# Attention phase: values as the held operand, turned probabilities of four heads streamed at once, output turned back and combined per step

## The edit

The turned probabilities of a step are kept for its four heads side by side. For each key tile TensorE holds the 64 columns of values and streams the 4 x 128 columns of the four heads; the selected sums land in the first 64 partitions of a bank, the window's in the last 64. A quarter of this work is done in each of the four head iterations, three heads after the step began, so it runs through the next step. The bank is copied to SBUF by ScalarE, turned back by TensorE (4 turnings for each step), and VectorE combines four heads with one multiplication and two additions. The penalty row and the new scratch buffers are placed in parts of the output buffer that are not yet in use, and three output tiles are kept where there were two. The scores, the masks, the exponentials and the turning of the probabilities are as before.

```diff
@@ -1156,22 +1156,24 @@
         c1 = sb("a_c1", [P, 16, 16])
         c2 = sb("a_c2", [P, 16, 16])
         bpen = sb("a_bpen", [P, 16])
-        pen = sb("a_pen", [P, S])
+        pen = T["yT"][:, 1, :]
         Sc = sb("a_S", [P, 3, KW])
-        pT = sb("a_pT", [P, 2, 11, P])
+        pT = sb("a_pT", [P, 2, 11, 4, P])
         mm = sb("a_mm", [P, 3, 2])
         nm = sb("a_nm", [P, 3, 2])
-        dn = sb("a_dn", [P, 3, 2])
-        rd = sb("a_rd", [P, 3, 2])
-        oN = sb("a_oN", [P, 2, QH, HD])
-        gsc = sb("a_gsc", [P, 3, 2])
+        dn = sb("a_dn", [P, 4, 4, 2])
+        rd = sb("a_rd", [P, 4, 2])
+        oN = sb("a_oN", [P, 3, QH, HD])
+        oT = T["yT"][:, 0, 0:BANK]
+        og = T["yT"][:, 0, BANK:S].rearrange("p (a b c) -> p a b c", b=2, c=HD)
+        gsc = sb("a_gsc", [P, 4, 2])
         PSel = pb("a_PSel", [P, 3, BANK])
         PC = pb("a_PC", [P, BANK])
         PT = pb("a_PT", [P, 2, BANK])
         POc = pb("a_POc", [P, BANK])
         PO = pb("a_PO", [P, BANK])
         q = sems(nc, ctx, "a_c a_cs a_csd a_cm a_ce a_cp a_ct a_cte a_co a_cod a_sp a_sd a_m a_e a_tp a_te a_po "
-                          "a_pod a_od a_oT a_oTe a_dve a_half")
+                          "a_ov a_oq a_pod a_od a_oN a_oNe a_dve a_half")
         block = ctx.enter_context(nc.Block())
         steps = [(i, kv) for i in range(NT) for kv in range(2)]
 
@@ -1219,10 +1221,10 @@
             def cmp_turn(s):
                 i, kv = steps[s]
                 pe.wait_ge(q["a_cp"], s + 1)
-                turned = i - 1 if kv == 0 else i
-                if turned > 0:
-
-                    pe.wait_ge(q["a_oTe"], turned)
+                if s >= 3:
+                    pe.wait_ge(q["a_pod"], s - 2)
+                if s >= 4:
+                    pe.wait_ge(q["a_oNe"], (s - 2) // 2)
                 for g in range(4):
                     last = nc.tensor.transpose(POc[0:N_CMP, g * P:(g + 1) * P], pc[:, g, :], T["ident"][:, :])
                 last.then_inc(q["a_ct"], 1)
@@ -1264,58 +1266,68 @@
                     last = nc.tensor.transpose(PT[:, at % 2, c * P:(c + 1) * P], Sc[:, u % 3, col:col + P], T["ident"][:, :])
                 last.then_inc(q["a_tp"], 1)
 
-            def values(u, kind):
-
-                i, kv, g = heads[u]
-                if kind == "s":
-                    if u:
-
-                        pe.wait_ge(q["a_pod"], u)
-                    pe.wait_ge(q["a_te"], group_base[u] + len(banks_of(i)))
+            def values(s, part):
+
+                i, kv = steps[s]
                 flat = [x for grp in banks_of(i) for x in grp]
-                V, dst = (N["vs"], 0) if kind == "s" else (N["vw"], HD)
-                mine = [(c, j) for c, (k, j, _) in enumerate(flat) if k == kind]
-                for m, (c, j) in enumerate(mine):
-                    last = nc.tensor.matmul(PO[:, dst:dst + HD], pT[:, u % 2, c, :], V[:, j, kv * HD:(kv + 1) * HD],
-                                            start=(m == 0), stop=(m == len(mine) - 1))
-                if kind == "w":
+                if part == 0 and s:
+                    pe.wait_ge(q["a_ov"], s)
+                for c in range(len(flat) * part // 4, len(flat) * (part + 1) // 4):
+                    kind, j, _ = flat[c]
+                    pe.wait_ge(q["a_te"], group_base[4 * s + 3] + c // 4 + 1)
+                    mine = [x for x, (k, _, _) in enumerate(flat) if k == kind]
+                    V, half = (N["vs"], slice(0, HD)) if kind == "s" else (N["vw"], slice(HD, P))
+                    last = nc.tensor.matmul(PO[half, :], V[:, j, kv * HD:(kv + 1) * HD], pT[:, s % 2, c, :, :],
+                                            start=(c == mine[0]), stop=(c == mine[-1]))
+                if part == 3:
                     last.then_inc(q["a_po"], 1)
+
+            def turn_values(s):
+
+                pe.wait_ge(q["a_ov"], s + 1)
+                pe.wait_ge(q["a_cte"], min(s + 3, len(steps)))
+                if s:
+                    pe.wait_ge(q["a_pod"], s)
+                if s >= 2:
+                    pe.wait_ge(q["a_oNe"], (4 * s - 5) // 8 + 1)
+                for g in range(4):
+                    last = nc.tensor.transpose(POc[:, g * P:(g + 1) * P], T["yT"][:, 0, g * P:(g + 1) * P], T["ident"][:, :])
+                last.then_inc(q["a_oq"], 1)
 
             def turn_out(i):
                 pe.wait_ge(q["a_od"], i + 1)
 
-                pe.wait_ge(q["a_cte"], min(2 * i + 3, len(steps)) - 1)
+                pe.wait_ge(q["a_cte"], min(2 * i + 4, len(steps)))
                 for p in range(4):
                     last = nc.tensor.transpose(POc[:, p * P:(p + 1) * P],
-                                               oN[:, i % 2, 2 * p:2 * p + 2, :].rearrange("p a b -> p (a b)"), T["ident"][:, :])
-                last.then_inc(q["a_oT"], 1)
+                                               oN[:, i % 3, 2 * p:2 * p + 2, :].rearrange("p a b -> p (a b)"), T["ident"][:, :])
+                last.then_inc(q["a_oN"], 1)
 
             cmp_scores(0)
             cmp_turn(0)
             cmp_out(0)
-            for u in range(-2, len(heads)):
+            for u in range(-2, len(heads) + 4):
+                s, g = u // 4, u % 4
+                more = 0 <= u and s + 1 < len(steps)
                 if u + 2 < len(heads):
                     scores(u + 2)
-                if u >= 0 and u % 4 == 0 and u // 4 + 1 < len(steps):
-                    cmp_scores(u // 4 + 1)
+                if g == 0 and more:
+                    cmp_scores(s + 1)
                 groups = len(banks_of(heads[u + 1][0])) if 0 <= u + 1 < len(heads) else 0
                 for n in range(min(2, groups)):
                     turn(u + 1, n)
-                if u >= 0:
-                    i, kv, g = heads[u]
-                    s = u // 4
-                    more = s + 1 < len(steps)
-                    if g == 2 and more:
-                        cmp_turn(s + 1)
-                    values(u, "s")
+                if g == 2 and more:
+                    cmp_turn(s + 1)
+                if 3 <= u < len(heads) + 3:
+                    values((u - 3) // 4, (u - 3) % 4)
                 for n in range(2, groups):
                     turn(u + 1, n)
-                if u >= 0:
-                    if g == 3 and more:
-                        cmp_out(s + 1)
-                    values(u, "w")
-                    if g == 0 and kv == 0 and i:
-                        turn_out(i - 1)
+                if g == 3 and more:
+                    cmp_out(s + 1)
+                if g == 3 and s >= 1:
+                    turn_values(s - 1)
+                if u % 8 == 4 and u >= 12:
+                    turn_out((u - 12) // 8)
             turn_out(NT - 1)
 
         @block.scalar
@@ -1337,47 +1349,55 @@
             def exps(u):
                 i, kv, g = heads[u]
                 b = u % 3
+                sums = dn[:, u // 4 % 4, g, :]
                 act.wait_ge(q["a_m"], u + 1)
+                if u >= 16:
+                    act.wait_ge(q["a_pod"], u // 4 - 3)
                 nc.scalar.activation(Sc[:, b, 0:(i + 1) * P], Sc[:, b, 0:(i + 1) * P], ACT.Exp, bias=nm[:, b, 0:1],
-                                     accum_out=dn[:, b, 0:1]).then_inc(q["a_e"], 1)
+                                     accum_out=sums[:, 0:1]).then_inc(q["a_e"], 1)
                 lo = S + (max(0, i - 2) - i + 2) * P
                 nc.scalar.activation(Sc[:, b, lo:KW], Sc[:, b, lo:KW], ACT.Exp, bias=nm[:, b, 1:2],
-                                     accum_out=dn[:, b, 1:2]).then_inc(q["a_e"], 1)
+                                     accum_out=sums[:, 1:2]).then_inc(q["a_e"], 1)
 
             def evacs(u):
                 i, kv, g = heads[u]
-                if u >= 2:
-
-                    act.wait_ge(q["a_po"], u - 1)
+                if u >= 8:
+                    act.wait_ge(q["a_po"], u // 4 - 1)
                 for n, grp in enumerate(banks_of(i)):
                     at = group_base[u] + n
                     act.wait_ge(q["a_tp"], at + 1)
-                    nc.scalar.activation(pT[:, u % 2, 4 * n:4 * n + len(grp), :],
+                    nc.scalar.activation(pT[:, u // 4 % 2, 4 * n:4 * n + len(grp), g, :],
                                          PT[:, at % 2, 0:len(grp) * P].rearrange("p (a b) -> p a b", b=P),
                                          ACT.Copy).then_inc(q["a_te"], 1)
 
+            def values_evac(s):
+                act.wait_ge(q["a_po"], s + 1)
+                if s:
+                    act.wait_ge(q["a_oq"], s)
+                nc.scalar.activation(oT, PO[:, :], ACT.Copy).then_inc(q["a_ov"], 1)
+
             def out_evac(i):
-                act.wait_ge(q["a_oT"], i + 1)
+                act.wait_ge(q["a_oN"], i + 1)
                 nc.scalar.activation(T["yT"][:, 4:8, i * P:(i + 1) * P], POc[:, :].rearrange("p (a b) -> p a b", b=P),
-                                     ACT.Copy).then_inc(q["a_oTe"], 1)
```

(85 more changed lines are left out.)

## The computation

```python
def nsa_mix(q, kc, vc, ks, vs, kw, vw, gate_logits, qn_g, kn_g, pe, cmp_w1, cmp_w2):
    ...
    def sel_block(args):
        ...
        s = jnp.einsum('bkgqd,bkqnld->bkgqnl', qc, kg) * scale
        kpos = ic[..., None] * SEL_BLOCK + jnp.arange(SEL_BLOCK)
        mask = kpos <= qp[None, None, :, None, None]
        p = masked_softmax(s.reshape(B, Hk, G, SEL_Q_BLOCK, -1), mask.reshape(B, Hk, 1, SEL_Q_BLOCK, -1))
        return jnp.einsum('bkgqm,bkqmd->bkgqd', p, vg.reshape(B, Hk, SEL_Q_BLOCK, -1, d).astype(f32))
    ...
    p_win = masked_softmax(s_win, win_mask)
    o_win = jnp.einsum('bkgiqr,bkird->bkgiqd', p_win, v_band.astype(f32))
    ...
    gates = jax.nn.sigmoid(gate_logits.astype(f32)).reshape(B, S, H, 3)
    o = gates[..., 0:1] * o_cmp + gates[..., 1:2] * o_sel + gates[..., 2:3] * o_win
```

## Baseline

| | |
|---|---|
| median of 3 runs | 3668.92 us |
| lowest, highest | 3636.87, 3685.48 us |
| the profiled execution: time, span | 3683.4, 3681.6 us |
| mean granted TensorE clock over the span | 0.873 |
| attention phase in the trace | about 270 to 829 us |
| busy over the whole span, PE / PEld / DVE / ACT | 3310.2 / 2786.5 / 1706.1 / 696.5 us |

### Profiler output for the unedited kernel

One profiled execution on the slowest core, in us unless ns is written; L12 is line 12 of the kernel. 1 busy time (PEld: TensorE's weight loads), 2 busy tenths in 40 slices (PEclk: granted clock), 3 DMA queues, 4 the chain that ended last, 5 costly groups with the idle time before them and its releaser, 6 DMA issues. The chain is left out here.

```text
span 3681.6 us, 56044 instructions
## 1 busy us (share of the span) xinstructions
PE 3310.2 (90%) x21393; PEld 2786.5 (76%) x21394; DVE 1706.1 (46%) x4060; ACT 696.5 (19%) x1476; POOL 342.5 (9%) x467
## 2 busy tenths in 40 slices
PE   7958999998888888798976999999999999999996
PEld 4547777773674747566446999999999999999985
DVE  3416555541545455455474444444444444434321
ACT  2113333331222222221121111111111111111000
POOL 0000000000110202011121000000011011110100
PEclk9975555568988889798987999999999999999998
DMA  2020000001000000000717999999899998888751
GB/s 109 0 55 4 1 1 1 1 1 48 1 1 18 1 18 1 18 1 1 256 46 227 299 297 302 301 295 304 281 287 294 297 305 274 280 261 262 234 156 28
DMA packets 389407, 512.34 MB, mean 139 GB/s; under 512 B 20472, under 2 KB 300696, under 8 KB 389272
## 3 DMA queue, kind: packets, MB, share of 16 engines
q1 hardware_dynamic: 368984, 441.21, 36.4%
q0 software_dynamic: 18848, 64.53, 6.7%
q10 hardware_dynamic: 1440, 4.74, 0.3%
HBM read 472.39 MB, written 38.04 MB: 139 GB/s over the span
## 5 line engine op out<-in xcount | busy, mean ns | idle before, releaser
L517 PE MATMUL x_PU<-x_hT,w 128*128 128x128 f32 (+5 forms) x8192 | 1018.4, 288 | 38.7 <-issue 38.7
L517 PEld LDWEIGHTS x_PU<-x_hT,w 128*128 128x128 f32 x8192 | 1004.8, 193 | 53.3 <-issue 46.3
L550 PE MATMUL x_PY<-x_act_T,x_w 128*128 128x128 f32 (+5 forms) x4096 | 519.4, 285 | 0.0
L550 PEld LDWEIGHTS x_PY<-x_act_T,x_w 128*128 128x128 f32 x4096 | 502.7, 191 | 3.1
L658 DVE TENSOR_SCALAR x_glu<-x_PU,x_bias 128x256 f32<-128x256 f32 x256 | 123.8, 484 | 529.2 <-PE x_PU L517 529.2
L630 ACT ACTIVATE x_sig<-x_glu 128x256 f32<-128x256 f32 x256 | 106.7, 417 | 1326.9 <-DVE x_glu L658 1326.9
L675 DVE TENSOR_SCALAR x_yT<-x_PY,x_bias 128x256 f32<-128x256 f32 x256 | 112.1, 480 | 382.1 <-PE x_PY L550 382.1
L731 POOL DMA_INDIRECT out_rows<-x_ysb,x_idx_out x54 | 86.9, 1609 | 1409.3 <-DVE x_ysb L687 1285.2
L1651 PE MATMUL f_PX<-xnT,f_W 128*128 128x512 f32 x384 | 176.2, 620 | 17.8 <-DMA f_W<-in_w_in 17.8
L1651 PEld LDWEIGHTS f_PX<-xnT,f_W 128*128 128x128 f32 x384 | 75.9, 199 | 119.7 <-issue 96.3
L921 PE MATMUL p_PP<-w_nsa,xnT 128*128 128x512 f32 (+1 forms) x384 | 141.7, 529 | 3.0 <-ACT gates L962 1.5
(11 more groups left out here) (904 smaller groups left out, 4394.3 us busy)
## 6 DMA issues: line engine op xcount, KB each, us to landing
w<-in_moe_w SPq DMA_DIRECT2D x256, 1024.0 KB, 7.7
x_w<-in_moe_w SPq DMA_DIRECT2D x64, 2048.0 KB, 7.7
f_W<-in_w_in SPq DMA_DIRECT2D x12, 512.0 KB
w_nsa<-in_w_in SPq DMA_DIRECT2D x8, 652.0 KB, 13.6
yT<-in_x SPq DMA_DIRECT2D x8, 512.0 KB, 6.6
c_W<-in_nsa_cmp_w SPq DMA_DIRECT2D x2, 2048.0 KB
wout<-in_w_out SPq DMA_DIRECT2D x8, 512.0 KB, 13.6
x<-in_x ACTq DMA_DIRECT2D x8, 512.0 KB
```

What stands on the lines that cost most here:

```text
L517: last = nc.tensor.matmul(PU[:, c % 4, side, 0:N], w1[c // 2][:, k, side, (c % 2) * P:(c % 2 + 1) * P], hT[:, k, 0:N], start=(k == 0), sto ...
L550: last = nc.tensor.matmul(PY[:, pair % 2, c % 2, 0:N], w2[c // 4][:, k, (c % 4) * P:(c % 4 + 1) * P], act_T[:, k, 0:N], start=(k == 0), st ...
```

## Expected

TensorE was taken to bound attention from 340 us on: 489 us at clock about 0.57 become 287 us of work at 0.85 plus some 15 us of waits, about 350 us, 140 us less; hence 3525 us, range 3445 to 3660.

## On the chip

Faster: a run takes 3.9% less time than it did.

The changed kernel takes 3526.7 us (median of 4 runs, 3520.31 to 3533.65) against 3677.2 us (4 runs, 3636.87 to 3689.46). The ratio is 0.961 with a 95% interval of 0.953 to 0.969, about 150 us less. The interval is taken over all runs, so the ratio is not exactly that of the two medians. The spans of the two profiled executions differ by as much, 3681.6 against 3531.8 us; both were among the longer runs of their kernels.

The account below looks back on a forecast made before the run.

Parts of the forecast that it names:

- The change gives TensorE nothing by instruction time: Attention, half clock: new 512-column value matmul about 1.8 us against 1.9 us for four heads; 64 turnings back add 14 us.
- Dense 128-row streams raise the clock early and keep it, though only 64 columns are held: Attention: about 3.4 us of dense streams behind the eight turnings of nearly every head; full clock granted early, mostly kept.
- The sign that the forecast read in the trace before: Kernel before, about 536.8 us: clock rose after eight turnings and four more in a row, 63 columns held in the last four.
- A mean clock of 0.85: Attention from 340 us on: mean clock 0.85 after the change, against about 0.57 before.
- The work grows from 279 to 287 us at full clock: Attention from 340 us on: 279 us of TensorE work at full clock becomes about 287 with the turnings back.
- Some 15 us of new waits: Attention from 340 us on: the change adds some 15 us of new waits on VectorE.
- The number, 3525 us: Whole kernel: predicted time 3525 us, from attention after 340 us taking about 350 us, 140 us less.
- VectorE's combining is off the path: Attention from 340 us on: VectorE's combining shrinks but is off the path; VectorE busy 32.57 of 60 us.
- Fewer loads of held operands: Value matmuls in attention: they wait on their weight loads at half clock; the prediction states no gain from fewer loads.

## Afterwards

### Why the prediction was right, and which of its terms missed

The main cause of the measured outcome is TensorE's granted clock in attention. TensorE was the bound there, busy for 485.63 of 490.50 us, at a mean clock of 0.56. The change gave it a clock of 0.97 and cut the stretch to 339.00 us, 151.5 us less, which is the whole difference between the spans. Dense streaming of the values is enough to raise the clock: with the kernel before left as it was, and only its value matmuls streaming their 64 columns twice, the time fell from 3659.13 us (the kernel before, run again beside it) to 3526.54 us (ratio 0.967, 0.962 to 0.972) at a clock of 0.96, although work was added. With the work on four heads at once and 64-column streams, doubling the streams alone took the time from 3591.66 to 3518.43 us. In the changed kernel the new turnings back could have helped to raise the clock as well; they were not tried alone.

Point by point:

- **The change gives TensorE nothing by instruction time.** Right. The forecast put the 512-column value matmul at 1.8 us at half clock, against 1.9 us for the four heads it replaces; it took 1.90 us. At full clock it took 0.91 us, against 0.89 us for four heads where the old form streams the values twice.
- **Dense 128-row streams raise the clock early and keep it, though only 64 columns are held.** Right in the outcome. The clock rose at about 341.7 us, behind a run of turnings and one such stream, and averaged 0.97 from 340 us on; no stretch of 20 us from there to 660 us was below 0.83. The sign that the forecast read in the trace before was weaker than it looked. There the clock rose behind turnings in a row, the last four with 63 columns held, at about 431, 537, 701 and 793 us. But every step has such a run, and at the nine others from about 340 us on the clock stayed at 0.50 after it. So the run was not enough by itself; the evidence that dense streams raise the clock is the doubled stream, not this sign.
- **A mean clock of 0.85.** Too low; it was 0.97. With the forecast 287 us of work, that is 296 us in place of 338 us, so this term made the forecast 42 us too slow.
- **The work grows from 279 to 287 us at full clock.** Too small. Busy time times clock grew from 272 to 303 us. The turnings back account for 9 us (0.59 us for four at full clock, 16 times) where 8 were counted. The rest was not separated. The step of lag carries values from before 340 us to behind it. And the product is a rough measure: where the kernel before only streams its values twice, with no lag and no turning back, it gives 300.53 x 0.96 = 289 us, though a value matmul there costs 0.22 us at full clock against 0.21 us.
- **Some 15 us of new waits.** Too small as well. TensorE's idle time in the stretch went from 490.50 - 485.63 = 5 us to 339.00 - 312.24 = 27 us, so 22 us are new. In the stretch from 340 to 660 us, 18.7 us of its waits were turnings waiting for exponentials, while VectorE's busy share rose from 55% (267.68 of 490.50 us) to 74% (249.38 of 339.00 us). The step of lag is not needed for such waits: where only the streams were doubled, TensorE was idle for 328.50 - 300.53 = 28 us, also at a high clock.
- **The number, 3525 us.** Its closeness to 3526.7 us is in part luck. The clock gained 42 us more than forecast, the work and the idle time took 28 us of that back, and about 350 us were forecast for the stretch where 339 us were measured. The forecast of 140 us less also started from 3668.92 us, where the median of the four runs of the kernel before is 3677.2 us, so the gain was 150.5 us.
- **VectorE's combining is off the path.** Right as long as the clock is low. With four heads at once but 64-column streams kept, the time was 3591.66 us (ratio 0.985, 0.977 to 0.993), and at half clock a step of four heads took 36.71 us against 36.67 us before; that kernel's gain came with a mean clock of 0.73. Why its clock rose to 0.73 without dense streams stays open. With dense streams, four heads at once took 3518.43 us against 3526.54 us, and the ranges of the runs overlap.
- **Fewer loads of held operands.** The forecast gave them no gain of their own, and the run with doubled streams bears it out: it loads as often as the kernel before and takes 3526.54 us.

On the clock, the Trainium skill bears in two places. The page "TensorE: Matmul & The Clock Gate", Part 1, says that the throttled state is the default and that activity of the engine releases it. The traces show a limit to that: in the kernel before, the records have TensorE busy for 59.88 of 60 us from 340 to 400 us, and the granted clock was 0.50 throughout. The same page, Part 4, says of turnings that the full clock does not engage for them, as they do not count as busy in the same way. Here turnings did run at full clock: in the kernel before, eight took 0.93 us from start to start (704.66 to 705.59 us) against 1.76 us at half clock (534.27 to 536.03 us).

```profile
704.66 1.09 PE L1264 MATMUL a_PT<-ident,a_S 128*128 128x128 f32 x8
705.59 1.67 PE L1279 MATMUL a_PO<-vs,a_pT 128*128 128x64 f32 x14
```

On this the measurement decides. Whether turnings help to raise the clock is not shown. In the kernel before a run of them stood ahead of all four rises from 340 us on, and also at nine places without a rise, as at this one, with the granted clock (0.50) of the 20 us around it:

```profile
648.13 1.97 PE L1264 MATMUL a_PT<-ident,a_S 128*128 128x128 f32 x8
649.89 1.06 PE L1227 MATMUL a_POc<-ident,a_pc 128*63 128x128 f32 x4
```

```profile
640.00:660.00 20.00, 20.00 (x65) 14.31 (x65) 9.65 (x25) 5.78 (x14) 0.00 (x0) 0.50 0.00 0
```

### What to carry to other kernels

When TensorE looks full, read the granted clock beside its busy share before counting instructions: 99% busy at a mean clock of 0.56 left a third of the time of that stretch to be had (490.50 to 328.50 us). Look for narrow streams that wait on loads of the held operand (here 64 columns against a load of 128), and make the streams wider, by swapping the operands or even by streaming the same columns twice, which cost 0.22 us in place of 0.21 us for each matmul at full clock and was worth 3.3%. Try this cheap edit first: it gave about as much as the rewrite (3526.54 and 3526.7 us), with no lag of a step, no turning back and no new buffers. It was tried in this one phase only, and only with 64 columns made 128.

### What was not expected of the hardware

- TensorE doing more finished sooner: 456 value matmuls with twice the columns brought the attention stretch from 340 us on from 490.50 to 328.50 us, with the clock going from 0.56 to 0.96.
- The same instructions were found at both clocks in one execution. With four heads at once and 64-column streams, the clock was 0.50 from 400 to 460 us and 1.00 from 620 to 680 us, and four runs spread over 50 us (3575.48 to 3625.72). The changed kernel's four runs spread over 13 us (3520.31 to 3533.65), the kernel before over 53 us (3636.87 to 3689.46).
- With four heads at once and 64-column streams, the full clock outlived idle time: from 620 to 680 us TensorE was busy for 55.67 of 60 us at 1.00, while 59.94 of 60 us busy with the same shapes at 0.50 had not raised it. In the kernel before it did not last: it was gone at about 711 us with TensorE busy for 4.94 of the 5 us around.
